# The 80 adaLN modulation blocks computed on VectorE instead of TensorE in a two-layer recurrent diffusion step

**Trace summary.** One profiled execution on the slowest core, in us unless ns is written; L12 is line 12 of the kernel. 1 busy time (PEld: TensorE's weight loads), 2 busy tenths in 40 slices (PEclk: granted clock), 3 DMA queues, 4 the chain that ended last, 5 costly groups with the idle time before them and its releaser, 6 DMA issues. The chain is left out here.

```text
span 3714.4 us, 49369 instructions
## 1 busy us (share of the span) xinstructions
PE 3374.4 (91%) x19579; PEld 3288.1 (89%) x19579; DVE 1938.8 (52%) x2395; ACT 797.1 (21%) x1557; POOL 1003.5 (27%) x435
## 2 busy tenths in 40 slices
PE   8899998987989999999997988888698999999996
PEld 8788888986989999999997877777698999999995
DVE  1333332222276666566666233434327777777775
ACT  1433332112041111111112332333204111111110
POOL 1112111112213333333330211111122344344440
PEclk8899999988999999999998988989899999999998
DMA  4111111112321111111122101101231111111112
GB/s 165 42 47 55 56 55 61 54 62 97 105 72 57 68 68 67 69 68 56 56 96 80 33 26 39 41 24 43 75 113 47 38 42 40 45 40 41 44 40 102
DMA packets 86089, 225.58 MB, mean 61 GB/s; under 512 B 8000, under 2 KB 45120, under 8 KB 85872
## 3 DMA queue, kind: packets, MB, share of 16 engines
q1 hardware_dynamic: 44064, 163.16, 12.7%
q10 hardware_dynamic: 41936, 61.17, 4.8%
HBM read 193.89 MB, written 30.41 MB: 60 GB/s over the span
## 5 line engine op out<-in xcount | busy, mean ns | idle before, releaser
L717 PE MATMUL bank<-xh,wh 128*128 128x384 f32 x3888 | 1357.3, 349 | 81.0 <-DVE xl L2090 35.3
L717 PE MATMUL bank<-xl,wh 128*128 128x384 f32 x3888 | 1332.0, 343 | 0.0
L717 PE MATMUL bank<-xh,wl 128*128 128x384 f32 x3888 | 1329.5, 342 | 0.0
L698 POOL TENSOR_TENSOR wh<-raw,ones 128x1024 fp32r<-128x1024 f32 x206 | 424.3, 2060 | 2611.8 <-PE bank L717 1584.6
L717 PEld LDWEIGHTS bank<-xh,wh 128*128 128x128 f32 x3888 | 756.0, 194 | 110.2 <-issue 78.3
L717 PEld LDWEIGHTS bank<-xl,wh 128*128 128x128 f32 x3888 | 756.9, 195 | 0.5
L717 PEld LDWEIGHTS bank<-xh,wl 128*128 128x128 f32 x3888 | 754.8, 194 | 0.0
L2111 DVE SCALAR_TENSOR_TENSOR cc<-pad,cw,cc 128x1024 f32<-128x1024 f32 x352 | 606.7, 1723 | 12.6
L700 POOL TENSOR_TENSOR wl<-raw,wh 128x1024 fp32r<-128x1024 f32 x206 | 574.0, 2786 | 16.2
L717 PE MATMUL bank<-hh,wh 128*128 128x384 f32 x1056 | 362.4, 343 | 34.0 <-DVE y L2155 14.9
L2141 DVE TENSOR_TENSOR y<-y,bank 128x384 f32<-128x384 f32 x480 | 263.2, 553 | 205.5 <-PE bank L717 202.4
(11 more groups left out here) (233 smaller groups left out, 2750.8 us busy)
## 6 DMA issues: line engine op xcount, KB each, us to landing
raw<-in_w SPq DMA_DIRECT2D x206, 512.0 KB, 3.3
ada_w<-in_ada SPq DMA_DIRECT2D x80, 512.0 KB, 3.6
residual_scratch<-y ACTq DMA_DIRECT2D x9, 1536.0 KB, 6.0
xg<-residual_scratch ACTq DMA_DIRECT2D x9, 1536.0 KB, 8.4
xr<-mixer_scratch ACTq DMA_DIRECT2D x16, 576.0 KB, 3.8
front<-in_ada SPq DMA_DIRECT2D x16, 512.0 KB, 7.9
y<-in_x SPq DMA_DIRECT2D x1, 4608.0 KB, 19.7
mixer_scratch<-hout ACTq DMA_DIRECT2D x24, 192.0 KB, 1.9
```

What stands on the lines that cost most here:

```text
L698: nc.gpsimd.tensor_tensor(wh[s][:, :], raw[s][:, :], ones[:, 0:1].broadcast_to([128, 1024]), ALU.mult).then_inc(w_hi[s], 1)
L717: return nc.tensor.matmul(out, lhsT, rhs, start=start, stop=stop)
```

**Old kernel.**

| what | value |
|---|---|
| median of 3 runs | 3712.99 us |
| profiled execution, its own time | 3716.3 us |
| its span | 3714.4 us |
| TensorE busy, matmuls | 3374.4 us (91%) |
| VectorE busy | 1938.8 us (52%) |
| GpSimd busy | 1003.5 us (27%) |
| ScalarE busy | 797.1 us (21%) |
| mean granted TensorE clock | 0.939 of full |
| the 80 `ada_w` loads, 512 KB each, median from issue to landing | 3.6 us |

**Reference program.**

```python
D_MODEL, DEPTH, D_FF = 1024, 2, 2816
cond = jax.nn.silu(c)                        # 2 vectors of 1024: c_ctx and c
mod = cond @ ada_w[l] + ada_b[l]             # ada_w[l]: 1024 x 6144, for both layers
shift1, scale1, gate1, shift2, scale2, gate2 = split(mod, 6)
xn = rmsnorm(x) * (1 + scale1) + shift1
y = mixer(xn)                                # layer 0: 4 mLSTM and 4 retention heads; layer 1: 4 GLA heads
x = x + gate1 * rmsnorm(y)
xn = rmsnorm(x) * (1 + scale2) + shift2
a, v = split(xn @ ffn_w_in, 2)
y = (gelu(depthwise_conv(a) + b) * v) @ ffn_w_out
x = x + gate2 * rmsnorm(y)
```

**Change tried.** The 80 blocks leave TensorE. VectorE computes each as two passes, one for each conditioning vector: a product of a 128 x 1024 weight tile (now with output features on partitions) with the vector broadcast over the partitions (`condb`), summed along the row. The weight tile has two buffers. In the heads the four blocks stand between the state updates and the head norm; in the feed-forward they stand in one piece at the end of the turn. The order of the loads on the SP queue follows. Tables of loop counts and the odd layer's use of the first buffer are left out here.

```diff
--- before.py
+++ after.py
...
@@ -388,7 +386,10 @@
         wh = [sb(f"wh{s}", [128, 1024], f32r) for s in range(2)]
         wl = [sb(f"wl{s}", [128, 1024], f32r) for s in range(2)]
         raw = [sb(f"raw{s}", [128, 1024]) for s in range(2)]
-        ada_w = sb("ada_w", [128, 1024])
+        ada_w = [sb(f"ada_w{s}", [128, 1024]) for s in range(2)]
+        condb = sb("condb", [128, 2, 1024])
+        products = sb("products", [128, 1024])
+        fresh = sb("fresh", [128, 4, 2])
         ident = sb("ident", [128, 128])
         ones = sb("ones", [128, 1])
         after = sb("after", [128, 2])
@@ -544,7 +545,8 @@
         w_hi = [sem(f"w_hi{s}") for s in range(2)]
         w_ready = [sem(f"w_ready{s}") for s in range(2)]
         w_used = [sem(f"w_used{s}") for s in range(2)]
-        ada_loaded, ada_used = sems("ada_loaded ada_used")
+        condb_loaded, condb_ready, ada_used = sems("condb_loaded condb_ready ada_used")
+        ada_loaded = [sem(f"ada_loaded{s}") for s in range(2)]
         la_free = sem("la_free")
         pj_full = [sem(f"pj_full{c}") for c in range(2)]
         pj_free = [sem(f"pj_free{c}") for c in range(3)]
@@ -604,12 +606,10 @@
                 seen.next(w_ready[s])
                 sp.dma_start(raw[s][:, :], a["w"][n]).then_inc(raw_loaded[s], 16)
 
-            def ada(n):
-
-                if seen.count.get(ada_used.name, 0):
-                    sp.wait_ge(ada_used, seen.before(ada_used))
-                seen.next(ada_used)
-                sp.dma_start(ada_w[:, :], a["ada"][n]).then_inc(ada_loaded, 16)
+            def ada(n, s):
+
+                sp.wait_ge(ada_used, seen.next(ada_used))
+                sp.dma_start(ada_w[s][:, :], a["ada"][n]).then_inc(ada_loaded[s], 16)
 
             def stream(name, turns, pattern):
 
@@ -622,7 +622,7 @@
                             weights(turn * nw + (n0 + w), (n0 + w) % 2)
                             w += 1
                         else:
-                            ada(turn * na + (a0 + c))
+                            ada(turn * na + (a0 + c), (a0 + c) % 2)
                             c += 1
                 if turns == 1:
                     once(0)
@@ -641,14 +641,20 @@
             for n in range(8, ADA_FRONT):
                 sp.wait_ge(front_used, n - 7)
                 sp.dma_start(front[:, n % 8, :], a["ada"][n]).then_inc(front_loaded[n % 8], 16)
-            stream("first", 1, "wwawawaa")
-            stream("head0", 1, "wawawawa")
-            stream("heads", 6, "wawawawa")
+            sp.dma_start(condb[:, :, :], a["condb"]).then_inc(condb_loaded, 16)
+            stream("first", 1, "ww")
+            for s in range(2):
+                sp.dma_start(ada_w[s][:, :], a["ada"][ADA_FRONT + s]).then_inc(ada_loaded[s], 16)
+            state["ada"] += 2
+            stream("first", 1, "ww")
+            stream("head0", 1, "wwaaaaww")
+            stream("heads", 6, "wwaaaaww")
             stream("last", 1, "waaaa")
-            stream("out0", 4, "ww")
-            stream("ffn_a", 1, "wawawawa")
-            stream("ffn_b", FP - 1, "wawawawaww")
-            stream("ffn_c", 1, "ww")
+            stream("out0", 1, "wwaaaa")
+            stream("out0", 3, "ww")
+            stream("ffn_a", 1, "wwww")
+            stream("ffn_b", FP - 1, "wwwwaaaaww")
+            stream("ffn_c", 1, "wwaa")
             stream("odd_first", 1, "wwwww")
             stream("odd", 3, "wwwwww")
             stream("odd_last", 1, "ww")
@@ -781,15 +787,6 @@
             def outputs_taken():
 
                 pe.wait_ge(hout_ready, n.before(hout_ready))
-
-            def ada(j):
-
-                if j == 0:
-                    claim(4)
-                pe.wait_ge(ada_loaded, n.next(ada_loaded, 16))
-                for k in range(KT):
-                    last = mm(mb[4][:, 2 * j:2 * j + 2], ada_w[:, k * 128:(k + 1) * 128], cond[:, k, :], k == 0, k == KT - 1)
-                last.then_inc(ada_used, 1)
 
             def gram(norm, g):
 
@@ -939,8 +936,6 @@
                 front_even(1, mlstm)
                 if not follows:
                     front_even(2, mlstm)
-                    for j in range(4):
-                        ada(j)
                     for t in range(8):
                         update_even(t, w)
                     for c in range(NC):
@@ -950,13 +945,11 @@
                 project(s, 0)
                 front_even(2, mlstm)
                 project(s, 1)
-                ada(0)
                 update_even(0, w)
                 update_even(1, w)
                 project(s, 2)
                 update_even(2, w)
                 update_even(3, w)
-                ada(1)
                 s = slot()
                 project(s, 0)
                 update_even(4, w)
@@ -967,14 +960,12 @@
                 project(s, 2)
                 for c in range(3):
                     read(c)
-                ada(2)
                 s = slot()
                 for g in range(2):
                     project(s, g)
                     for c in range(3 * g + 3, 3 * g + 6):
                         read(c)
                 project(s, 2)
-                ada(3)
 
 
             def gate_logits(d):
@@ -1131,18 +1122,11 @@
                 return part, part_ready
 
             def ffn(layer):
-                with_ada = layer == 0
-                if with_ada:
-                    ada(0)
                 for j in range(1, 4):
                     project_all(slot())
-                    if with_ada:
-                        ada(j)
                 with n.loop(pe, f"pe.ffn{layer}", FP - 1):
                     for j in range(4):
                         project_all(slot())
-                        if with_ada:
-                            ada(j)
                     down()
                 return down_last()
 
@@ -1651,6 +1633,8 @@
                 pre(0, 0, g)
 
 
+            act.wait_ge(condb_loaded, 16)
+            fn(condb[:, :, :], condb[:, :, :], ACT.Silu).then_inc(condb_ready, 1)
             act.wait_ge(xl_ready, n.before(xl_ready))
             act.dma_start(gbias[:, :], a["gbias"]).then_inc(mix_loaded, 16)
             act.dma_start(m0[:, :], a["m0"]).then_inc(mix_loaded, 16)
@@ -1856,11 +1840,20 @@
                 lower(1)
                 lower(2)
 
-            def conditioning(column):
-
-                dve.wait_ge(ada_used, n.next(ada_used, 4))
-                give(v.tensor_tensor(mod[:, bass.ds(column, 4), :], mb[4][:, 0:8].rearrange("p (c g) -> p c g", g=2),
-                                     b3(ada_b[:, bass.ds(column, 4)], 2), ALU.add), mb_free[4])
+            def ada(j):
+
+                s = j % 2
+                dve.wait_ge(ada_loaded[s], n.next(ada_loaded[s], 16))
+                for g in range(2):
+                    link(v.tensor_tensor_reduce(products[:, :], ada_w[s][:, :], condb[:, g, :], 1.0, 0.0, ALU.mult, ALU.add,
+                                                fresh[:, j, g:g + 1]), ada_used if g else dve_order)
+
+            def conditioning(column, blocks_=range(4)):
+
+                for j in blocks_:
+                    ada(j)
+                link(v.tensor_tensor(mod[:, bass.ds(column, 4), :], fresh[:, :, :],
+                                     b3(ada_b[:, bass.ds(column, 4)], 2), ALU.add))
 
 
             def bcast(col, g):
@@ -1956,6 +1949,7 @@
                 for g in range(3):
                     (front_mlstm if mlstm else front_ret)(g)
                 states_even(mlstm)
+                conditioning(ada_turn)
                 acts(2, 5)
                 acts(3, 4)
                 n.next(mb_free[2], 5)
@@ -1969,7 +1963,6 @@
                         link(v.tensor_tensor(num[:, :, d, 0:CH], num[:, :, d, 0:CH], b3(rr[:, :, d], CH), ALU.mult))
                     link(v.tensor_tensor(o, o, num[:, :, 1, 0:CH], ALU.add))
                 head_norm(o, num[:, :, 1, 0:CH], CH)
-                conditioning(ada_turn)
                 dve.wait_ge(gate_ready, n.next(gate_ready))
                 for g, bank in enumerate((4, 0, 1)):
                     gated(g, bank, gT[:, tg(g)], hout)
@@ -2230,6 +2223,7 @@
             link(v.tensor_copy(cl[32:36, :], crow[32:36, 0:T:CH]))
             link(v.tensor_tensor(ms[:, 1, :], ms[:, 0, :], cl[:, :], ALU.subtract))
             link(v.tensor_tensor(g3(ur), g3(gr), b3(cl[:, :], CH), ALU.subtract), gates_rows)
+            dve.wait_ge(condb_ready, 1)
             conditioning(ADA_FRONT)
             dve.wait_ge(cols_ready, 1)
             link(v.memset(v1[:, :, 128:129], 1.0))
@@ -2337,6 +2331,7 @@
     tokens = np.concatenate([np.asarray(x_prompt)[0], np.asarray(x_sample)[0]], 0)
     arrays = {"x": tokens.T.reshape(KT, 128, T).transpose(1, 0, 2)}
     arrays["cond"] = np.stack([np.asarray(c_ctx), np.asarray(c)[0]], 1).reshape(KT, 128, 2).transpose(1, 0, 2)
+    arrays["condb"] = np.broadcast_to(np.stack([np.asarray(c_ctx), np.asarray(c)[0]])[None], (128, 2, D))
     ada_w, ada_b = np.asarray(ada_w), np.asarray(ada_b)
```

(39 more changed lines are left out.)

**Estimate beforehand.** The prediction took TensorE to bound the kernel and summed front 20, heads 52, first pair 7, looped turns 5 and end -10 to 74 us gained: 3640 us, range 3590 to 3715.

**Effect.** Faster: a run takes 0.56% less time than it did.

The changed kernel takes 3697.03 us (median of six runs, 3693.69 to 3699.1 us), against 3715.89 us for the kernel before in six runs. The ratio is 0.9944, 95% interval 0.9931 to 0.9958: about 19 us faster, where 73 us were forecast. The profiled execution spans 3696.0 us, against 3714.4 us.

The account below looks back on a forecast made before the run.

Parts of the forecast that it names:

- In the looped turns the gain is about nil, 0 to 10 us in all: Ten looped feed-forward turns: VectorE's piece does not fit, TensorE stalls, so the gain is 0 to 10 us in all.
- The stall itself: Looped feed-forward turns: TensorE stalls 6 to 8 us per turn while VectorE finishes its work before emptying the down banks.
- the 4 us of banks taken off: Looped feed-forward turns: four banks that TensorE fills ahead, 4 us, are subtracted from its stall.
- TensorE gets 7.4 us per turn back; the seven heads give 52 us: Four blocks at 1.84 us each cost TensorE 7.4 us per turn; seven overlapped heads give 7 x 7.5 = 52 us.
- The front gives 20 us: four blocks, and the 13 us that TensorE waited for their loads: Front: about 20 us gained, from four blocks off TensorE and its 13 us of waits for their loads.
- A pass takes about 1.3 us, the piece about 15 us with GpSimd's stretch: VectorE: a pass with its sum 1.3 us, the four-block piece about 12 us, nearer 15 us with GpSimd's splits.
- The rival, a pass at half rate: Summed-output pass takes 2.3 us; turns grow about 8 us more, the end another 8; about 3735 us; slower overall given 0.16.
- TensorE stalls at the down banks: Looped feed-forward turns: VectorE empties the down banks late, so TensorE stalls 6 to 8 us per turn.
- The first pair gives 7 us: First feed-forward pair, ahead of the looped turns: 7 us gained.
- The end loses 10 us: After the last feed-forward pair: the piece stands between the remainders and the last down sums, about 10 us lost.

**Why the prediction was wrong.**

The main cause: in the feed-forward of layer 0 the four blocks at the turn's end lengthen VectorE's sequence by 15 us. TensorE, which before was busy without a gap in the looped turns (574.2 of 574.2 us over seven), now waits in each of them, 14.9 us in the first and 6.8 us in each of the nine others, and then runs for some microseconds at half its clock. With the same passes placed between the down sums, where VectorE has short pauses, the kernel took 3628 us instead of 3697 us. Against that loss stand about 63 us won in the front and the heads.

- *In the looped turns the gain is about nil, 0 to 10 us in all.* This step failed: they lost 20 us over nine turns (82.0 to 84.3 us each). The stall itself was sized right: 6 to 8 us per turn were forecast and 6.8 us came. Before, VectorE paused 5.49 + 9.48 = 15.0 us in a turn, and the 15.0 us piece fills that, so sparing TensorE 7.4 us does not shorten VectorE's turn. (With the 4 us of banks taken off, as the step says, its terms give only about 3 us; nothing came off, since the stall stands ahead of the down sums.) The term put at nothing is the clock. After a wait of 6.8 us the granted clock was 0.50 for 5.6 us, which cost 2.7 us more. A turn is then 75 us of TensorE's own (with the passes left out it was busy 75.2 us a turn), 6.8 us and 2.7 us, 84.5 us; 7.4 us spared and 9.5 us paid are a loss of 2.1 us a turn, 19 us in nine.
- *TensorE gets 7.4 us per turn back; the seven heads give 52 us.* The sum was met, with 55.6 us, but by luck: the heads do not each give 7.5 us. The piece does fit in VectorE's wait for the reads (21.4 us, now 5.8 us), yet the three stretches between mLSTM heads gave nothing (274.9 to 276.5 us). In two of them TensorE's waits grew from 13.9 to 26.5 us, for VectorE's `pr`, `qw` and head norm, and its mean clock fell from 0.93 to 0.89: there the head's own chain sets the pace. What made up for it is the stretch up to the last head's first state copy: the sum had left the last head's four blocks out, but with them TensorE spent 18.1 us on seven blocks there and waited 9.9 us for loads (below), and the stretch became 27.4 us shorter.
- *The front gives 20 us: four blocks, and the 13 us that TensorE waited for their loads.* It gave 7.2 us. The 13.3 us are the total of the whole trace. Of TensorE's waits before, from 90 to 240 us and from 820 to 1960 us:

```profile
PE bank L717 <- DMA ada_w<-in_ada: 3.3, 1, 3.3
...
PE bank L717 <- DMA ada_w<-in_ada: 9.9, 3, 3.3
```

  So only 3.3 us were there to win in the front, 10.7 us with the blocks; the other 9.9 us stood in the last head. Of the 10.7 us the gates' chain took a part back: VectorE's gate rows ended at 152.6 instead of 148.3 us (two of their products took 2.87 instead of 1.35 us), and TensorE's wait for ScalarE behind them grew from 7.5 to 13.3 us. VectorE had finished its blocks by 164 us, but then waited 13.3 us for the end of the same chain.
- *A pass takes about 1.3 us, the piece about 15 us with GpSimd's stretch.* Right: 1.23 us undisturbed, and 15.0 us in the turn of the trace, with 1.06 us for the load and two passes stretched to 2.69 and 3.30 us. The rival, a pass at half rate, did not come about. The Trainium skill (GPSIMD Engine Reference, Specifications) says that GpSimd shares its SBUF interfaces with VectorE and gets in the way of instructions with two SBUF inputs. The trace agrees: both long passes overlap a split, while the down sums, with one input in PSUM, kept their 0.56 us next to one.
- *TensorE stalls at the down banks.* It stalled earlier, at the projection banks, since ScalarE runs the GELU ahead of the value copies. The place was wrong, but it is not what cost the time: with the copies ahead of the GELU, the wait moved to the down banks (89.8 us in all, after 75.8 us) and the kernel took 3710 us.
- *The first pair gives 7 us.* Failed: it gave 0.7 us, and the turn behind it lost 6.2 us. From the first pair's remainders to the second's the kernel before took only 74.1 us: VectorE comes to the first remainders late, behind the clearing of `y` (7.74 us), and TensorE was busy all the while (89.3 of 90 us from 1110 us on). In the changed kernel TensorE waits 14.9 us in that turn for ScalarE's value copy, and with the passes of the feed-forward left out it still waited 9.5 us, so the piece is only a part of that wait.
- *The end loses 10 us.* It lost 14.5 us. The piece there takes 14.4 us, 3.98 us of it a wait for the third block's load, and the first down sums wait for it: TensorE stands still for 11.7 us, and its clock is at 0.50 behind that (1915 to 1920 us).

In sum, forecast against measured: front 20 and 7, heads 52 and 56, first pair and looped turns 12 and -26, end -10 and -15. The last head and layer 1 add -4. Stretches of this size repeat to some 5 us: three kernels with the same code up to the end of the output projection reached that point 4 to 6 us later than the changed kernel.

**What to carry to other kernels.**

Work that is moved to an idle engine is paid for where it stands in that engine's order, so first add up the engine's pauses per turn: here the two long ones were 15 us, but up to 7.4 us of that, an estimate from TensorE's blocks, existed only because TensorE was doing the work that was to be moved. Put such work into pauses that remain, between steps that another engine paces and that have buffers ahead; there the same passes cost 19 us instead of 87 us. Where a stretch has a second chain, as the front had in the gates and the mLSTM heads in their own steps, the freed time counts only up to that chain. And look where in the trace a total of waits stands before counting it to a stretch: of 13.3 us of waits for loads, 3.3 us lay in the front.

**What the runs showed of the hardware.**

A single wait of TensorE of 6.8 us was followed by 5.6 us at a granted clock of 0.50, with products 0.32 us apart instead of 0.173 us, so that this wait cost about 9.5 us. The Trainium skill (TensorE: Matmul & The Clock Gate, Part 1) lists 1.2 GHz as TensorE's clock when idle and 2.4 GHz when busy. The trace agrees: the products behind the wait ran at 0.50, the others of that turn at 1.00. A row product of 1,024 fp32 columns with its sum took 1.23 us on VectorE with 0.08 us to read the sum, hardly more per column than the plain product (1.36 us for 1,152). A split of GpSimd that falls into a convolution of eight steps lengthens it from 10.53 to 14.07 us.
